# Attention values of a hybrid encoder: projected with the weights stationary, then turned per class tile

## The edit

The values are projected as queries and keys are, with the weights stationary and 512 tokens streaming, six chunks for each group. ScalarE copies each chunk into a new tile `vT`, by channel. Then TensorE turns each class tile, two transposes of 128 channels for each, and two tiles share one PSUM bank of four; VectorE and ScalarE copy the banks into `V` in turn. The weights of the next block are cut at other places in the order of ScalarE and VectorE.

```diff
+        vT = at("vT", 180, [P, 2, TOKENS])
...
-                    if p - 2 < 6:
-                        pe.wait_ge(q_ev, 6 * g + p - 1)
-                    else:
-                        pe.wait_ge(kv_ev, KVB[g] + p - 7)
+                    pe.wait_ge((q_ev, kv_ev, vt_ev)[(p - 2) // 6], 6 * g + (p - 2) % 6 + 1)
...
-                    for b in range(2):
+                    for b in range(3):
                         n = 3 * g + b
...
-                    pe.wait_ge(b_cut, 3 * g + 3)
-                    for s, r, classes, a in PLANS[g][1]:
-                        bank_free(g, p)
-                        tokens_first(p, 3 * g + 2, [[of_class(x[:, k, :], s, g, r, classes, a, P) for k in range(KT)]
-                                                    for x in (xhigh, xlow)])
-                        p += 1
+
+                def turn_values(g):
+
+                    if g:
+                        pe.wait_ge(pt_evA, first_unit[g])
+                        pe.wait_ge(pt_evD, first_unit[g])
+                    pe.wait_ge(vt_ev, 6 * (g + 1))
+                    for j in range(VP[g]):
+                        if j >= 4:
+                            i = j - 4
+                            pe.wait_ge(*((v_evA, VA[g] + i // 2 + 1) if i % 2 else (v_evD, VD[g] + i // 2 + 1)))
+                        for v in (2 * j, 2 * j + 1):
+                            s, r, classes, a = PLANS[g][1][v]
+                            for hp in range(2):
+                                at_col = (v % 2) * GW + hp * P
+                                mm = pe.transpose(ps[:, 4 + j % 4, at_col:at_col + P],
+                                                  of_class(vT[:, hp, :], s, g, r, classes, a, P), ident[:, :])
+                        mm.then_inc(v_T, 1)
                     pe.wait_ge(q_ev, 6 * (g + 1))
-                    pe.wait_ge(kv_ev, KVB[g + 1])
+                    pe.wait_ge(kv_ev, 6 * (g + 1))
...
                     pe.wait_ge(s_exp, 4 * (n + 1))
+                    if n == first_unit[g]:
+                        pe.wait_ge(v_evA, VA[g + 1])
+                        pe.wait_ge(v_evD, VD[g + 1])
...
                     project(g)
+                    turn_values(g)
...
-                    high_block(act, 3 * g + 3)
+                    for hp in range(2):
+                        for c in range(NCH):
+                            p = 12 + hp * NCH + c
+                            act.wait_ge(p_mm, PB[g] + p + 1)
+                            act.activation(vT[:, hp, c * CH:(c + 1) * CH], ps[:, 6 + p % 2, :], ACT.Copy).then_inc(vt_ev, 1)
+                            if (hp, c) == (0, 2):
+                                high_block(act, 3 * g + 3)
+                    for j in range(1, VP[g], 2):
+                        act.wait_ge(v_T, VPB[g] + j + 1)
+                        act.activation(V[:, 2 * j:2 * j + 2, :], ps[:, 4 + j % 4, :].rearrange("p (v e) -> p v e", v=2),
+                                       ACT.Copy).then_inc(v_evA, 1)
...
-                    for v in range(len(PLANS[g][1])):
-                        p = 12 + v
-                        dve.wait_ge(p_mm, PB[g] + p + 1)
-                        dve.tensor_copy(V[:, v, :], ps[:, 6 + p % 2, 0:GW]).then_inc(kv_ev, 1)
-                        if v == 4:
-                            low_block(dve, 3 * g + 3)
+                    low_block(dve, 3 * g + 3)
+                    for j in range(0, VP[g], 2):
+                        dve.wait_ge(v_T, VPB[g] + j + 1)
+                        dve.tensor_copy(V[:, 2 * j:2 * j + 2, :], ps[:, 4 + j % 4, :].rearrange("p (v e) -> p v e", v=2)) \
+                           .then_inc(v_evD, 1)
```

More of the change, by code:

```diff
@@ L471, in encoder @@
         o_st = sems("o_st", 3)
-        PB = [sum(12 + len(PLANS[h][1]) for h in range(g)) for g in range(NG + 1)]
-        KVB = [sum(6 + len(PLANS[h][1]) for h in range(g)) for g in range(NG + 1)]
+        vt_ev, v_T, v_evA, v_evD = sem("vt_ev"), sem("v_T"), sem("v_evA"), sem("v_evD")
+        PB = [18 * g for g in range(NG + 1)]
+        VP = [len(v) // 2 for _, v in PLANS]
+        VPB = [sum(VP[:g]) for g in range(NG + 1)]
+        VD = [sum((n + 1) // 2 for n in VP[:g]) for g in range(NG + 1)]
+        VA = [sum(n // 2 for n in VP[:g]) for g in range(NG + 1)]
         units = [(g, i, t) for g in range(NG) for i, t in enumerate(PLANS[g][0])]
-        BLOCK_END = [PB[n // 3] + (6, 12, 12 + len(PLANS[n // 3][1]))[n % 3] for n in range(9)] + \
+        BLOCK_END = [PB[n // 3] + 6 * (n % 3 + 1) for n in range(9)] + \
                     [PB[NG] + NT * (m + 1) for m in range(3)]
```

## What the kernel has to compute

```python
GROUPS = ((128, 1), (512, 4), (2048, 16))          # (window, dilation)

xn = rmsnorm(x, norm1_g[l])
proj = xn @ w_in[l]
q = proj[..., :ATT_W].reshape(B, S, N_GROUPS, HEADS_PER_GROUP, HEAD_DIM)
k = proj[..., ATT_W:2 * ATT_W].reshape(B, S, N_GROUPS, HEADS_PER_GROUP, HEAD_DIM)
v = proj[..., 2 * ATT_W:3 * ATT_W].reshape(B, S, N_GROUPS, HEADS_PER_GROUP, HEAD_DIM)
u = proj[..., 3 * ATT_W:]
for g, (win, dil) in enumerate(GROUPS):
    o, lse = dilated_group(q[:, :, g], k[:, :, g], v[:, :, g], ..., dil, (win // 2) // dil)
...
# dilated_group: positions split into dil residue classes, a band of keys in each class
s = jnp.einsum('bnqrhe,bnkrhe->bnqrhk', qb, kw) + bias
p = jnp.exp(s - m)
o = jnp.einsum('bnqrhk,bnkrhe->bnqrhe', p, vw) / den[..., None]
...
# then Fourier mixing, gates, and 16 experts of expert choice
```

## Where the time went without the edit

| what | before |
|---|---|
| time, median of 3 runs | 3467.32 us (3466.83 to 3471.26) |
| span of the profiled execution | 3481.5 us |
| mean granted TensorE clock of that execution | 0.952 |
| TensorE matmul busy | 3295.9 us (95%) |
| TensorE weight load busy (overlaps) | 2868.7 us (82%) |
| VectorE busy | 1858.5 us (53%) |
| ScalarE busy | 1433.8 us (41%) |
| token-stationary matmuls, lines 549 to 551, 624 each | 203.7, 203.6 and 203.5 us busy |

### One profiled run, no edit

One profiled execution on the slowest core, in us unless ns is written; L12 is line 12 of the kernel. 1 busy time (PEld: TensorE's weight loads), 2 busy tenths in 40 slices (PEclk: granted clock), 3 DMA queues, 4 the chain that ended last, 5 costly groups with the idle time before them and its releaser, 6 DMA issues. The chain is left out here.

```text
span 3481.5 us, 45734 instructions
## 1 busy us (share of the span) xinstructions
PE 3295.9 (95%) x17656; PEld 2868.7 (82%) x17656; DVE 1858.5 (53%) x2770; ACT 1433.8 (41%) x1969; POOL 122.3 (4%) x133
## 2 busy tenths in 40 slices
PE   6999999999999999985999999999999999999994
PEld 4978989896487786544999999999999999999993
DVE  4140221305334332276677777777776777777774
ACT  4030120312333321323555555655565555555553
POOL 0000000000000000000000000000000000000000
PEclk9969979699999999986999999999999999999997
DMA  4000000003132335223677767777677767776774
GB/s 161 25 32 25 14 18 25 31 13 109 44 98 87 95 121 175 91 79 130 227 235 239 241 220 245 235 239 231 238 244 234 241 229 237 234 242 222 246 227 160
DMA packets 456895, 543.03 MB, mean 156 GB/s; under 512 B 13131, under 2 KB 372811, under 8 KB 456684
## 3 DMA queue, kind: packets, MB, share of 16 engines
q1 hardware_dynamic: 449644, 516.71, 44.1%
q0 software_dynamic: 7168, 25.17, 3.2%
HBM read 502.37 MB, written 39.47 MB: 156 GB/s over the span
## 5 line engine op out<-in xcount | busy, mean ns | idle before, releaser
L1432 PE MATMUL ps<-xsplit,wh 128*128 128x384 f32 x4096 | 1168.9, 360 | 2.2 <-DVE xsplit L1527 2.2
L1434 PE MATMUL ps<-xsplit,wl 128*128 128x192 f32 x4096 | 1026.6, 251 | 0.0
L1520 DVE TENSOR_TENSOR wl<-raw,wh 128x2048 fp32r<-128x2048 f32 x384 | 876.7, 2283 | 116.4 <-ACT wh L1477 115.3
L1477 ACT ACTIVATE wh<-raw 128x2048 fp32r<-128x2048 f32 x384 | 734.1, 1912 | 349.1 <-PE ps L1456 323.2
L1434 PEld LDWEIGHTS ps<-xsplit,wl 128*128 128x128 f32 x4096 | 784.0, 191 | 0.6
L1432 PEld LDWEIGHTS ps<-xsplit,wh 128*128 128x128 f32 x4096 | 770.2, 188 | 3.0 <-issue 2.4
L1491 ACT ACTIVATE low<-ps 128x384 f32<-128x384 f32 x256 | 126.0, 492 | 435.4 <-PE ps L1434 435.4
L1536 DVE TENSOR_TENSOR gu<-ps,low 128x384 f32<-128x384 f32 x256 | 142.8, 558 | 221.1 <-ACT low L1491 220.0
L1049 DVE TENSOR_TENSOR glow<-graw,ghigh 128x1024 fp32r<-128x1024 f32 x72 | 88.1, 1225 | 235.7 <-ACT ghigh L1005 235.7
L549 PE MATMUL ps<-whigh,xhigh 128*128 128x256 f32 x624 | 203.7, 326 | 3.5 <-ACT u L683 2.8
L550 PE MATMUL ps<-wlow,xhigh 128*128 128x256 f32 x624 | 203.6, 326 | 0.0
(11 more groups left out here) (205 smaller groups left out, 4626.7 us busy)
## 6 DMA issues: line engine op xcount, KB each, us to landing
raw<-in_w_exp_gate_dram SPq DMA_DIRECT2D x128, 1024.0 KB, 5.6
raw<-in_w_exp_up_dram SPq DMA_DIRECT2D x128, 1024.0 KB, 7.8
raw<-in_w_exp_down_dram SPq DMA_DIRECT2D x128, 1024.0 KB, 6.9
graw<-in_w_gate_dram SPq DMA_DIRECT2D x96, 256.0 KB, 2.9
wraw<-in_w_in_dram SPq DMA_DIRECT2D x12, 1024.0 KB, 5.0
graw<-in_w_four_br_dram SPq DMA_DIRECT2D x24, 384.0 KB, 3.5
xin<-in_x_dram SPq DMA_DIRECT2D x12, 512.0 KB, 3.9
xres<-in_x_dram SPq DMA_DIRECT2D x12, 512.0 KB, 3.6
```

The source lines that it names most:

```text
L1432: pe.matmul(ps[:, bank, 0:2 * CAP], wh[:, q % AHEAD, tile], xsplit[:, k, :, :].rearrange("p s t -> p (s t)"), start=k == 0, stop=False)
L1434: mm = pe.matmul(ps[:, bank, CAP:2 * CAP], wl[:, q % AHEAD, tile], xsplit[:, k, 0, :], start=False, stop=k == KT - 1)
L1477: act.activation(cut_part(wh, q), raw_part(q), ACT.Copy).then_inc(w_high, 1)
L1520: dve.tensor_tensor(cut_part(wl, q), raw_part(q), cut_part(wh, q).bitcast(F32), ALU.subtract).then_inc(w_cut, 1)
```

## Expected

The prediction took TensorE to bound the attention stage while it projects. Chunks 98, transposes 23, copies 4 and clock 2 make 127 us for 198, a gain of 71 us: 3396 us, between 3376 and 3414.

## Timing with the edit

Change in run time: -2.7%.

The changed kernel takes 3375.4 us (median of 4 runs, 3367.73 to 3380.66) for 3469.29 us before (4 runs, 3466.83 to 3475.64): 93.9 us less. The ratio of the two is 0.9727, with a 95% interval of 0.9704 to 0.9750. The span of the profiled execution is 3374.0 us at a mean granted clock of 0.956.

The account below looks back on a forecast made before the run.

Parts of the forecast that it names:

- TensorE bounds these blocks, so what it saves comes off the end: Three value blocks, 198.3 us together: TensorE busy throughout, VectorE and ScalarE nearly idle, so its savings shorten the kernel.
- The slow pace is the strided stationary loads and not the clock: Value projection, groups 1 and 2: strided token columns make a matmul cost 0.233 to 0.238 us, against 0.120 us dense.
- Streaming 512 tokens against dense weights takes 5.44 us for a chunk, 98 us in all: New value projection: chunks of 24 matmuls take 5.44 us like keys; six chunks times three groups give 98 us.
- 84 transposes at 0.28 us make 23 us, and the last copies 4 us: Between projection and first scores: 84 added transposes cost 23 us, last copies of projection and turning 4 us in all.
- The clock may fall sooner in the units, 2 us: Attention units after the value blocks: less dense work before them may drop the clock some microseconds sooner; 2 us allowed.
- the sum of the prediction: Three value blocks: 98 + 23 + 4 + 2 = 127 us for 198, a gain of 71 us.

## Looking back

### Why the prediction had the cause right and the size too small

**The main cause.** The kernel became 93.9 us faster (3469.29 to 3375.4 us) because TensorE no longer reads token columns at a stride of four or more fp32 elements in the projection of the values. The three value blocks, each the stretch from a group's last key copy to its last copy into `V`, fell from 198.3 to 110.5 us together, by 87.8 us. Before, in groups 1 and 2, where the stationary tile took every 4th or 8th token, a matmul cost 0.233 to 0.24 us, and in group 0, with consecutive tokens, 0.120 us, all at a granted clock of 1.00. With consecutive tokens put in for the strided ones, and everything else as before, the value blocks of these groups fell from 89.49 and 68.50 us to 46.07 and 34.55 us, and the kernel by 71.7 us (ratio 0.9791, interval 0.9773 to 0.9809). So 77.4 of the 87.8 us that the blocks lost come from the stride. The other 10.4 us are what the new form brings beside it: 97.9 us of 512-token chunks and 12.6 us of turning (the transposes from `vT` to `V`), for the 120.9 us that 42 tiles of consecutive tokens take.

**"TensorE bounds these blocks, so what it saves comes off the end": right.** The blocks lost 87.8 us in the trace and the kernel 93.9 us in time. VectorE, which the prediction calls nearly idle there, was busy for 8.42 of 40.31 us in group 0 and for about a tenth of the other two blocks; TensorE was busy without a gap even so (40.27 of 40.31 us).

**"The slow pace is the strided stationary loads and not the clock": right.** With 128 and with 64 of the 256 value columns streaming, the block of group 1 took 89.49 and 89.42 us, as with all of them: the load alone sets the pace. The clock is ruled out too, since the blocks took these times at a granted clock of 0.53 and 89.49 us at 1.00 before, while a dense stream of 512 columns takes 0.43 us a matmul at 0.50 and 0.227 us at 1.00.

**"Streaming 512 tokens against dense weights takes 5.44 us for a chunk, 98 us in all": right.** The chunks took 5.44 us, 97.9 us together. What makes this cheap is that the tokens stream in the order in which they lie, and not only that the weights are stationary. With the tokens streaming in class order instead, a chunk took 10.35 to 11.04 us and the two blocks 63.9 us more, which gives most of the gain back (3444.37 us in one run). A strided read costs in either operand of these fp32r matmuls, and the change is fast because it leaves the strided reads to the 56 transposes of groups 1 and 2, where 672 matmuls (28 tiles of 24) had them before.

**"84 transposes at 0.28 us make 23 us, and the last copies 4 us": this is the step that failed.** The 84 transposes took 10.39 us, 0.124 us each. The wait in each group for the last copy of the projection adds 2.2 us, where 4 us were allowed for copies, so the turning took 12.63 us, for 27 us in the sum; issued twice, the transposes added 9.67 us. The price of 0.28 us had been read from four transposes between the first units of group 2, from 630.07 to 631.18 us of the trace before, through which the granted clock was 0.50 (the level of 1.2 GHz). The duration of 1.11 us also has the end of the last one in it, which a run of 28 pays once. In the rows below, the first two are the units around these four, where TensorE was busy for 5.98 of 7.80 and 3.94 of 7.00 us; the third is the turning of group 1 after the change, right behind a dense projection.

```profile
625.20:633.00 7.80, 5.98 (x36) 4.80 (x36) 4.13 (x29) 4.63 (x24) 0.00 (x0) 0.72 0.42 134
633.00:640.00 7.00, 3.94 (x20) 3.56 (x20) 4.64 (x18) 3.60 (x10) 0.00 (x0) 0.50 0.00 0
...
333.45:338.34 4.89, 4.14 (x34) 4.05 (x34) 2.56 (x4) 2.39 (x4) 0.00 (x0) 1.00 0.65 214
```

There the clock is 1.00 (2.4 GHz), and 24 to 32 transposes follow each other without a gap. How much of the difference is the clock and how much the short run was not separated. The stretch from which a duration is taken must have the clock and the length of run of the place for which it is used.

**"The clock may fall sooner in the units, 2 us": no such cost was seen.** The blocks, turning included, ran at 1.00. In the first 9 us of the units of group 1 the granted clock was 0.81 for 1.00 before, but it was 0.68 and 0.78 there in variants of the kernel before without any turning. The units of groups 1 and 2 took 78.21 and 52.32 us for 77.18 and 52.90 us, and those of group 1 took 79.52 and 80.41 us in these variants.

**What adds up.** With the measured 12.6 us instead of 27, and without the 2 us for the clock, the sum of the prediction gives the 87.8 us of the trace instead of 71. Taken off the 3467.3 us from which the prediction started, that is 3379.5 us; the changed kernel took 3375.4. The measured medians differ by 6 us more than the blocks do. The runs of the changed kernel differ by 12.9 us among themselves and those before by 8.8 us, and the units of group 0 (scores, softmax and the product with `V`) can explain such differences: in four executions without the change, with as many instructions of the same size up to its end, this stage took 79.46, 62.32, 59.99 and 72.33 us, at granted clocks of 0.66, 0.89, 0.91 and 0.74. In three executions with the change or a variant of it, it took 59.34, 64.15 and 65.73 us. The 20 us by which the two profiles differ in this stage are therefore mostly chance. Whether the change shifts its mean by a few microseconds, and so where the last 6 us come from, stays open.

**Where the price of a stride begins.** The later projection for the Fourier mixing reads every 2nd token as its stationary tile, and the timeline of ScalarE in the kernel before shows its pace:

```profile
683.85 0.39 ACT L683 ACTIVATE u<-ps 128x256 f32<-128x256 f32 x1 [9.10 <-PE ps L551]
686.73 0.39 ACT L683 ACTIVATE u<-ps 128x256 f32<-128x256 f32 x1 [2.50 <-PE ps L551]
689.61 0.39 ACT L683 ACTIVATE u<-ps 128x256 f32<-128x256 f32 x1 [2.50 <-PE ps L551]
```

A tile takes 2.88 us there, as with consecutive tokens, against 5.60 us at every 4th token. The step thus lies above 8 and at or below 16 bytes from one element to the next. The Trainium skill, "Advanced Engine Details and Errata", section "Memory Cachelines", says that SBUF is read in lines of 16 bytes and that at least two accesses must fall into a line to hide its latency. By that rule a stride of two fp32 is free and one of four is not, and the projections agree: 2.88 us a tile at two for 5.60 at four in the stationary operand, and 11.04 us a chunk at four for 5.44 in the stream, where two was not tried. The f32 tiles that are turned don't follow it: at a stride of four a transpose cost 0.121 us for 0.109 dense, and why was not tried. The Trainium skill's page "SBUF — State Buffer", in the note on cachelines in its section "Door 1: The DMA port swizzle", adds that fp32 can stride by four for free; here a stride of four cost 5.60 us for 2.88, so the measurement decides against that figure.

### What to carry to other kernels

Before a matmul is fed from a strided view, compare its pace with that of the same shape on consecutive columns, in one trace and at one granted clock: here a stride of 16 bytes about doubled the time of fp32r matmuls, in the stationary operand as in the stream, and cost f32 transposes little. Where a class order is needed, project in the order in which the data lies and permute the small result, since 56 strided transposes took the place of 672 strided matmuls and cost 0.13 us each. Price added work from a stretch with the clock and the density that it will have, not from a sparse stage nearby: the price read there, 0.28 us a transpose, was more than twice the 0.124 us measured.

### What the runs showed of the hardware that was not expected

- The pace of a strided fp32r load did not depend on the granted clock: 89.49 us for 384 matmuls at 1.00 with 256 columns, 89.49 us at 0.53 with 128 and 89.42 us at 0.53 with 64.
- The price of the stride differs by use. A load of 128 strided fp32r columns takes 0.233 us, 1.8 ns a column; 512 strided columns of a stream take 0.46 us, 0.9 ns a column, for 0.227 us dense. Strided f32 tiles that are transposed cost little: issuing the turning twice added 3.87 us for 32 transposes at a stride of four, 2.75 us for 24 at eight or four, and 3.05 us for 28 dense ones: 0.121, 0.115 and 0.109 us each. Why the load of the fp32r tile pays so much more than that of the f32 tile was not tried.
- A stride of eight was a little dearer than one of four as stationary operand (5.76 to 5.79 us a tile for 5.60) and a little cheaper in the stream (10.35 us a chunk for 11.04).
